# Token columns of the feed-forward products cut 512, 272, 272 in place of 352, 352, 352

**Profiler page.** How to read it: one execution, slowest core, us unless ns; L and a number is a source line. 1 busy time by engine, 2 the same in 40 slices (tenths; PEclk the granted TensorE clock), 3 DMA queues, 4 the chain that set the end, 5 groups by cost and what they waited for, 6 DMA issues and landing times.

```text
span 1805.7 us, 32551 instructions
## 1 busy us (share of the span) xinstructions
PE 1761.9 (98%) x13848; PEld 1711.4 (95%) x13848; DVE 730.7 (40%) x1480; ACT 611.4 (34%) x1357; POOL 488.6 (27%) x296
## 2 busy tenths in 40 slices
PE   7999999999999999999999999999999999999997
PEld 6899999999999998898899999999999999999997
DVE  6933814616513133435762265213531253125323
ACT  6623533434334334444343333102320132013313
POOL 1131121311221111111354354323431243224510
PEclk9999999999999999999999999999999999999999
DMA  6333223313325435576443223111211121112212
GB/s 167 98 83 95 67 82 97 105 50 104 87 89 163 157 96 163 178 222 194 146 147 96 68 74 94 58 40 56 89 52 48 53 88 59 47 53 87 83 36 85
DMA packets 243053, 173.98 MB, mean 96 GB/s; under 512 B 20630, under 2 KB 232067, under 8 KB 242524
## 3 DMA queue, kind: packets, MB, share of 16 engines
q1 hardware_dynamic: 207580, 131.28, 24.9%
q10 hardware_dynamic: 35328, 40.62, 6.8%
HBM read 134.14 MB, written 48.15 MB: 101 GB/s over the span
## 4 chain that ended last, share of the span: by engine, by line
PE 91%; DVE 6%; issue 1%; ACT 1%; DMA 1%; POOL 0%; ACTq 0%; DVEq 0%; SPq 0%; POOLq 0%
PE dense L211 44%; PE dense L236 27%; PE dense L2221 5%; PE work L1536 2%; PE work L211 1%; PE work L1585 1%; PE work L1529 1%; PE work L1054 1%; PE work L1546 1%; DVE xs L378 1%; PE work L1159 1%; PE work L1146 0%; PE work L2169 0%; PE work L1156 0%; PE work L1179 0%
## 5 line engine op out<-in xcount | busy, mean ns | idle before, releaser
L200 POOL TENSOR_TENSOR WL<-Wraw,WH 128x1024 fp32r<-128x1024 f32 (+1 forms) x124 | 297.4, 2399 | 958.7 <-ACT WH L195 841.1
L236 PE MATMUL dense<-hH,WH 128*128 128x352 f32 x1104 | 369.7, 335 | 0.5 <-POOL WL L200 0.5
L236 PE MATMUL dense<-hH,WL 128*128 128x352 f32 x1104 | 356.0, 322 | 0.0
L236 PE MATMUL dense<-hL,WH 128*128 128x352 f32 x1104 | 355.1, 322 | 0.0
L211 PE MATMUL dense<-hH,WH 128*128 128x352 f32 x840 | 272.4, 324 | 0.0
L211 PE MATMUL dense<-hL,WH 128*128 128x352 f32 x840 | 269.3, 321 | 0.0
L211 PE MATMUL dense<-hH,WL 128*128 128x352 f32 x840 | 269.2, 321 | 0.0
L211 PE MATMUL dense<-gH,WH 128*128 128x352 f32 x768 | 247.5, 322 | 1.4 <-POOL WL L200 0.8
L211 PE MATMUL dense<-gL,WH 128*128 128x352 f32 x768 | 247.8, 323 | 0.0
L211 PE MATMUL dense<-gH,WL 128*128 128x352 f32 x768 | 247.8, 323 | 0.0
L195 ACT ACTIVATE WH<-Wraw 128x1024 fp32r<-128x1024 f32 (+1 forms) x125 | 129.8, 1038 | 260.9 <-PE dense L211 241.4
(11 more groups left out here) (364 smaller groups left out, 2462.5 us busy)
## 6 DMA issues: line engine op xcount, KB each, us to landing
Wraw<-in_w_in SPq DMA_DIRECT2D x51, 512.0 KB, 4.4
Wraw<-in_w_up SPq DMA_DIRECT2D x32, 512.0 KB, 4.0
Wraw<-in_w_down SPq DMA_DIRECT2D x32, 512.0 KB, 3.6
cache<-in_cache_win SPq DMA_DIRECT2D x20, 512.0 KB, 7.1
qkv_scratch<-fill ACTq DMA_DIRECT2D x54, 176.0 KB, 2.0
raw<-qkv_scratch SPq DMA_DIRECT2D x6, 1584.0 KB, 10.7
out_win_s<-in_cache_win ACTq DMA_DIRECT2D x16, 512.0 KB, 3.9
gb_scratch<-fill ACTq DMA_DIRECT2D x24, 176.0 KB, 3.4
```

The costliest lines, as they stand in the source:

```text
L200: G.tensor_tensor(WL[:, s, 0:k], Wraw[:, s, 0:k], WH[:, s, 0:k].bitcast(F32), ALU.subtract).then_inc(sem("w_split"), 1)
L236: ins = PE.matmul(dense[t][:, 0:TN], w[:, s, k, :], x[:, k, TN * t:TN * t + TN], start=(k == 0 and i == 0), stop=(k == KD - 1 and i == 2))
```

**Old kernel.**

- time, median of 3 runs: 1805.47 us
- span of the profiled execution: 1805.7 us
- TensorE matmul busy: 1761.9 us (98%), 13848 matmuls
- VectorE, ScalarE, GpSimd busy: 730.7, 611.4, 488.6 us
- share of TensorE in the chain that ended last: 91%
- granted TensorE clock, mean: 0.995
- feed-forward layer: about 1080 to 1806 us of the span

**Reference program.**

```python
x = x + merged @ w_out
h2 = rms_norm(x, norm2)
x = x + jnp.square(jax.nn.relu(h2 @ w_up)) @ w_down      # w_up 1024 x 4096, w_down 4096 x 1024
y = rms_norm(x, final_norm)
```

**Change tried.** Inside the feed-forward layer's products, all but the last group's down products, job 0 takes columns 0 to 511, job 1 512 to 783 and job 2 784 to 1055. A function `mlp_job` takes the place of `job` there, and relu, the two VectorE operations, the high and low parts and the addition to x1 use the same cuts. The squared norm (rms2) is still made in thirds, and the last group's down products keep 352 columns.

```diff
--- before.py
+++ after.py
@@ -1671,9 +1671,27 @@
         uH, uL = hH, hL
         xcol = room[:, 0:NT9 * P].rearrange("p (t d) -> p t d", d=P)
         sq_in, sq_sum = room[:, NT9 * P:NT9 * P + T], room[:, NT9 * P + T:NT9 * P + 2 * T]
-        uf, relu = (room[:, T * x:T * x + T].rearrange("p (g t) -> p g t", g=NG) for x in range(2))
-        rms2 = sq_sum.rearrange("p (g t) -> p g t", g=NG)
-        sq2_in = relu.rearrange("p g t -> p (g t)")
+        uf, relu = (room[:, T * x:T * x + T] for x in range(2))
+        rms2 = sq_sum
+        sq2_in = relu
+        MLP_CUTS = ((0, 512), (512, 272), (784, 272))
+
+        def mlp_cols(t):
+
+            return slice(MLP_CUTS[t][0], sum(MLP_CUTS[t]))
+
+        def mlp_job(pe, n0, n, t, xH, xL, before_last=None):
+
+            if t == 0:
+                pe.wait_ge(sem("w_split"), n + 3)
+            pe.wait_ge(sem(f"d_free{t}"), n)
+            s, cols, w = n0 % 2, mlp_cols(t), MLP_CUTS[t][1]
+            for k in range(KD):
+                if k == KD - 1 and before_last:
+                    before_last()
+                for i, (wt, x) in enumerate(((WH, xH), (WH, xL), (WL, xH))):
+                    ins = PE.matmul(dense[t][:, 0:w], wt[:, s, k, :], x[:, k, cols], start=(k == 0 and i == 0), stop=(k == KD - 1 and i == 2))
+            ins.then_inc(sem("d_done"), 1)
         sc_y = ExitStack()
         wdH, wdL = sb("wdH", [P, 6, KD, P], F32R, sc_y), sb("wdL", [P, 6, KD, P], F32R, sc_y)
         y, fnorm = sb("y", [P, 3, D], F32, sc_y), sb("fnorm", [P, D], F32, sc_y)
@@ -1816,8 +1834,8 @@
                     for t in range(NG):
                         k = 24 * q + 3 * m + t
                         pool.wait_ge(sem("u_hi"), k + 1)
-                        cols = slice(TN * t, TN * t + TN)
-                        G.tensor_tensor(uL[:, m, cols], uf[:, t], uH[:, m, cols].bitcast(F32), ALU.subtract).then_inc(sem("u_lo"), 1)
+                        cols = mlp_cols(t)
+                        G.tensor_tensor(uL[:, m, cols], uf[:, cols], uH[:, m, cols].bitcast(F32), ALU.subtract).then_inc(sem("u_lo"), 1)
                     split_lo(pool, n0 + m, n0 + m + 2 + 16 * q)
                 for m in range(6 if last else 8):
                     if last:
@@ -1913,11 +1931,11 @@
                         if t < NG:
                             done(act, n0 + m + 16 * q, t)
                             act.wait_ge(sem("u_lo"), 24 * q + 3 * m + t + 1)
-                            A.activation(relu[:, t], dense[t][:, 0:TN], ACT.Relu).then_inc(sem(f"d_free{t}"), 1)
+                            A.activation(relu[:, mlp_cols(t)], dense[t][:, 0:MLP_CUTS[t][1]], ACT.Relu).then_inc(sem(f"d_free{t}"), 1)
                         if t >= 1:
                             act.wait_ge(sem("u_made"), 24 * q + 3 * m + t)
                             done(act, n0 - 1 + 16 * q, t - 1)
-                            A.activation(uH[:, m, TN * (t - 1):TN * t], uf[:, t - 1], ACT.Copy).then_inc(sem("u_hi"), 1)
+                            A.activation(uH[:, m, mlp_cols(t - 1)], uf[:, mlp_cols(t - 1)], ACT.Copy).then_inc(sem("u_hi"), 1)
                     split_hi(act, n0 + m, n0 + m + 2 + 16 * q, (n0 + m + 2) // 2 + 5 + 8 * q)
                     if m < 6:
                         kept_rows(q, m // 2, m % 2)
@@ -2053,20 +2071,22 @@
 
             for t in range(NG):
                 dve.wait_ge(sem("sq_total"), t + 1)
-                chV.link(dve, V.tensor_scalar(rms2[:, t], work[t][:, 0:TN], 1.0 / D, EPS, ALU.mult, ALU.add))
-                chV.link(dve, V.reciprocal(rms2[:, t], rms2[:, t]))
+                cols = slice(TN * t, TN * t + TN)
+                chV.link(dve, V.tensor_scalar(rms2[:, cols], work[t][:, 0:TN], 1.0 / D, EPS, ALU.mult, ALU.add))
+                chV.link(dve, V.reciprocal(rms2[:, cols], rms2[:, cols]))
 
             def group(q):
                 for m in range(8):
                     for t in range(NG):
                         dve.wait_ge(sem(f"d_free{t}"), N_MLP + m + 1 + 16 * q)
-                        chV.link(dve, V.tensor_tensor(uf[:, t], relu[:, t], relu[:, t], ALU.mult))
-                        V.tensor_tensor(uf[:, t], uf[:, t], rms2[:, t], ALU.mult).then_inc(sem("u_made"), 1)
+                        cols = mlp_cols(t)
+                        chV.link(dve, V.tensor_tensor(uf[:, cols], relu[:, cols], relu[:, cols], ALU.mult))
+                        V.tensor_tensor(uf[:, cols], uf[:, cols], rms2[:, cols], ALU.mult).then_inc(sem("u_made"), 1)
                 for m in range(8 if q < 3 else 0):
                     for t in range(NG):
-                        x = x1[:, m, TN * t:TN * t + TN]
+                        x = x1[:, m, mlp_cols(t)]
                         done(dve, N_MLP + 8 + m + 16 * q, t)
-                        V.tensor_tensor(x, x, dense[t][:, 0:TN], ALU.add).then_inc(sem(f"d_free{t}"), 1)
+                        V.tensor_tensor(x, x, dense[t][:, 0:MLP_CUTS[t][1]], ALU.add).then_inc(sem(f"d_free{t}"), 1)
             for q in range(4):
                 group(q)
 
@@ -2171,7 +2191,7 @@
                             ins.then_inc(sem("x_cols"), 1)
             pe.wait_ge(sem("h_lo"), 42 + KD - 1)
             for t in range(NG):
-                job(pe, N_MLP, N_MLP, t, gH, gL, before_last=lambda: pe.wait_ge(sem("h_lo"), 42 + KD))
+                mlp_job(pe, N_MLP, N_MLP, t, gH, gL, before_last=lambda: pe.wait_ge(sem("h_lo"), 42 + KD))
                 if t == 1:
                     pe.wait_ge(sem("sq_added"), KD + 1)
                     pe.wait_ge(sem("x1_made"), 3 * KD + 6)
@@ -2181,12 +2201,12 @@
             def group(q, first):
                 for m in range(first, 8):
                     for t in range(NG):
-                        job(pe, N_MLP + m, N_MLP + m + 16 * q, t, gH, gL)
+                        mlp_job(pe, N_MLP + m, N_MLP + m + 16 * q, t, gH, gL)
                 for m in range(8 if q < 3 else 0):
                     for t in range(NG):
                         if m == 0:
                             pe.wait_ge(sem("u_lo"), 24 * q + 25 + t)
-                        job(pe, N_MLP + 8 + m, N_MLP + 8 + m + 16 * q, t)
+                        mlp_job(pe, N_MLP + 8 + m, N_MLP + 8 + m + 16 * q, t, uH, uL)
             group(0, 1)
             for q in range(0, 3):
                 group(q + 1, 0)
```

**Outcome.** Change in run time: +0.34%.

| | before | after |
|---|---|---|
| time, median of 10 runs each | 1806.64 us | 1812.32 us |
| ratio, 95% interval | | 1.0034 (1.0023 to 1.0046) |
| span of the profiled execution | 1805.7 us | 1807.4 us |
| first to last start of an up matmul | 647.35 us | 653.53 us |

The kernel got slower by 0.34%, some 6 us. The two spans differ by less, because the stages ahead of the feed-forward layer, which the change doesn't touch, happened to run 4.5 us shorter in the profiled execution of after: the layer's first up matmul started at 1043.7 us there and at 1048.2 in the profile of before (so the layer begins earlier than the 1080 us in the table of before). The profile of before has two stretches at half clock in those stages, at 850 and 877 us, and that of after has none.

The account below looks back on a forecast made before the run. TensorE was taken to bound the feed-forward layer; a set stayed at 476.8 ns against 477, with at worst 1 us of stalls at turns and perhaps 0.5 us given back, giving 1805.5 us, range 1798 to 1823.

Parts of the forecast that it names:

- TensorE bounds the feed-forward layer, and the other engines are off the path: Feed-forward layer: TensorE busy all the time at clock 1.00, one matmul per 159.0 ns; VectorE, ScalarE and GpSimd don't pace it.
- The 12 ns that a 352-column matmul takes beyond its columns is fixed: Feed-forward matmuls: 512 columns take 225.6 ns, 272 take 125.6; a set of three costs 476.8 ns against 477, no change.
- 272 columns take 125.6 ns, and the weight load still hides behind them: Narrow feed-forward matmuls: a matmul with its load needs 118 ns, under 125.6, so the load doesn't set the pace; 7 ns spare.
- The strongest way to the other side: Fresh weight loads hold 2688 narrow matmuls to 132 ns, losing 6.4 ns each, 17 us: 1822 us; slower had chance 0.30.
- The bound of 118 ns for a matmul with its load: From a row of 18 f32 matmuls, 128 moving columns and a 128x128 load each: 127 ns apiece, 118 without the tail.
- At worst a few tenths of a microsecond stall at each of the four turns from up to down products: Turns from up to down: a 5.7 us chain against 6.0 us from two 272-column jobs; at worst 1 us in all.
- The longer first job gives back 0.5 us at its wait for the last activations: First product of the feed-forward layer: its longer job 0 gives back perhaps 0.5 us at the wait for the last activations.

**Why the kernel got slower, and where the prediction failed.**

What was measured: 1806.64 us before, 1812.32 after, a ratio of 1.0034 (1.0023 to 1.0046). The main cause is the pace of the wide matmuls: one of 512 columns takes 231.2 ns from start to start where a fixed cost per matmul would have given 225.6. The forecast was 1805.5 us, no change, with a range of 1798 to 1823 us. The time lies in that range and the change is a third of a per cent, but it is clear of the noise, and it came from a term that the forecast had put at nothing. That the time stayed in the range is in part luck: the range reached up to 1823 us for narrow matmuls held back by their weight loads, and those were not held back.

- **TensorE bounds the feed-forward layer, and the other engines are off the path: right but for one place.** TensorE is busy all the time at full clock from 1200 to 1700 us after the change, and most of the extra time is in its own starts. The exception is the wait for the third product's weights, below.
- **The 12 ns that a 352-column matmul takes beyond its columns is fixed, so 512 columns take 225.6 ns and a set of 512, 272 and 272 costs what three of 352 do: this is the step that failed.** 512 columns take 231.2 ns. Their column time, one column a cycle at 2.4 GHz, is 213.3 ns, so 17.8 ns are left over, where 352 columns have 13.0 and 272 have 12.1. The cost was taken as fixed from a single width. A set costs 482.1 ns in place of 479.0; 1344 sets make 4.2 us, and 0.3 us more goes at the borders between jobs. These 4.5 us are nearly three quarters of the 6.2 us that the layer grew by, from the first start of an up matmul to the last. (The pace of 159.0 ns that the 12 ns came from was itself a little low: of the 629 matmuls counted in 100 us two had started before, and the mean over the layer is 159.7 ns.)
- **It is the width, and not the place, a full bank, the load or the neighbours.** With the wide job put last, into another bank and other columns, 512 columns took 231.2 ns again. With cuts of 480, 288 and 288 columns a set cost 482.1 ns and the layer took 4.5 us more than before, its waits unchanged and the clock full throughout, so a full bank isn't needed, nor a fall of the clock. Two kernels with a different cut for each group gave 12 to 14 ns above the column time from 272 to 352 columns and 16 to 18 ns from 400. With 64 of the 128 weight columns loaded, 512 columns still took 230.4 ns. In the trace of the changed kernel, the 512-column matmuls of the down products during which VectorE, ScalarE and GpSimd were idle took 232.5 ns and those beside a busy GpSimd 231.2; those with no DMA transfer under way took 232.3 ns in down products and 230.4 in up products. So contention doesn't explain it either. What in the chip makes a wide matmul dearer was not found. At half clock nothing was left over: 512 columns took 427 ns and 352 took 293, their column times at 1.2 GHz. The Trainium skill, "TensorE: Matmul & The Clock Gate", section "Back-to-back issue gap", gives N / 2.4 + 2.5 ns for an isolated warm matmul, by which 512 columns take 215.8 ns (an estimate from its formula), and about 131 ns for 512 columns in a stream of loads and matmuls. These runs, with a fresh load for each matmul, show 231.2 ns, above both, and the measurement decides.
- **272 columns take 125.6 ns, and the weight load still hides behind them: right, 125.4 ns.** The strongest way to the other side, the narrow matmuls at 132 ns, was the wrong one: the narrow ones held, the wide ones didn't. The bound of 118 ns for a matmul with its load, from a row of 18 matmuls of 128 columns, was too high by 6 ns: in jobs of 96 to 224 columns the pace settled at 112 ns. The starts inside that row lie 112 ns apart too, but for one of 205 and one of 133 ns, which raised the mean. The Trainium skill, "TensorE: Matmul & The Clock Gate", section "LDWEIGHTS (loading the stationary operand)", gives columns / 1.2, which is 106.7 ns for 128. The measured floor lies 5 ns above that.
- **At worst a few tenths of a microsecond stall at each of the four turns from up to down products: none came.** The chain behind a wide job (relu, two VectorE operations, copy, subtraction) took 4.1 us where 5.7 were estimated, against 6.0 us of cover.
- **The longer first job gives back 0.5 us at its wait for the last activations: the wait went, and the time came back as another wait.** Before, TensorE waited 0.73 us in the first up job for the last activations; after, not at all. But the third product's low weights stand in GpSimd's queue behind the work on the first product, and that behind VectorE's making of the norm, three pairs of operations of 0.52 and 2.35 us, which no cut changes. From the first up matmul to the third product's first it took 26.72 us before and 26.94 after. The gap there grew from 1.13 to 2.05 us from start to start; over all waits of the layer that leaves 0.1 us more.
- **A term that the forecast did not have: half clock.** Within 0.4 us of the end of that wait the granted clock fell to 1.2 GHz for 3.4 us, which cost 1.6 us. It did so in a second profile of the changed kernel too. With the wide job last TensorE did not wait there (it waited 1.73 us in the first up job instead), the clock did not fall, the layer took 1.8 us less, and the kernel 1809.1 us. In the three profiles with a gap of 2.05 to 2.18 us at this place the fall followed, in the five with a shorter one it didn't. That the longer gap sets it off is still not shown: no run varied the gap alone, and an idle stretch of 2.14 us in an earlier stage (here it was 1.76), the same in both kernels, was followed by half clock in the profile of before and by full clock in that of after.

The sum: 4.5 us of pace, 1.6 us of half clock and 0.1 us of waits are the layer's 6.2 us, beside 5.7 us between the medians.

**What to carry to other kernels.**

A constant found as "measured pace less column time" at one width is not known to be a constant at another: ask for a second width in the trace before spreading it over a new cut, and here a cut into equal thirds beat an uneven one because the rest grows with width. When the sum of columns and the number of matmuls stay the same, only the bend of the curve of time over width counts, and it can be a few nanoseconds times a thousand sets. A wait removed ahead of a fixed chain on another engine can come back at the next wait. And a new or longer pause of TensorE is a place to look at the granted clock: here half clock followed it and cost 1.6 us, though a longer pause in an earlier stage passed without.

**What the hardware showed beyond that.**

- The time between starts of f32 matmuls with a fresh 128x128 load each settles at 111.7 to 111.8 ns whatever the width from 96 to 224 columns, though the first two starts of such a job lie only 43 to 99 ns apart, and from 272 columns on it is the column time plus 12 to 18 ns: more at the wide end, unevenly (18.2 ns in one kernel at 480 columns, 15.9 at 496, 17.8 at 512).
- At half clock the rest vanishes: starts 427 ns apart at 512 columns and 293 at 352, against column times of 426.7 and 293.3 ns at 1.2 GHz. At 2.4 GHz the same matmuls carry 17.8 and 13.0 ns more than their column time.
- The paces repeat to 0.1 ns between executions (231.17 ns twice), yet differ between the up and the down products of the same width: 230.2 and 232.4 ns at 512 columns, 160.1 and 159.0 at 352. So something other than the width counts for a nanosecond or two, perhaps where the operands lie; that was not tried.
- VectorE's squaring of 352 columns took 1.04 us on average before the change and that of 512 columns 0.69 after (both from 1100 to 1700 us), when none of the latter met GpSimd's work. The multiplication behind it shows the two cases apart: before, 28 of them ran with GpSimd idle in 0.53 us, and 56 beside it in 1.20 us.
- An idle stretch of TensorE of 2.14 to 2.16 us, at one place in eight profiles, was followed by half clock in three of them and by full clock in five.
